# The one-hot for the gates' low part: from VectorE's tensor_scalar to a scaled copy on ScalarE

## The chip, the cores and the metric

The kernel runs on one core of a Trainium2 chip. The metric is the device time of one execution in microseconds; several executions are timed and their median is compared. Five engines with queues of their own take part: TensorE (PE; PEld is its weight load), VectorE (DVE), ScalarE (ACT), GpSimd (POOL) and SyncE (SP, which issues the loads). Each executes its own queue in order; between engines the order comes from semaphores alone.

## The reference, cut to what matters

One decoder layer over 256 tokens of width 1024: modulated RMSNorm, two kinds of attention, an output projection, then PEER, which is the part that this change touches:

```python
def chunk(hc):                       # 128 tokens
    q = (hc @ wq).reshape(T, 8, 2, 128)
    s1, s2 = ...                     # scores against 2 x 128 sub-keys
    v1, i1 = lax.top_k(s1, 16); v2, i2 = lax.top_k(s2, 16)
    cand = (v1[..., :, None] + v2[..., None, :]).reshape(T, 8, 256)
    sc, ci = lax.top_k(cand, 16)
    e = i1[ci // 16] * 128 + i2[ci % 16]      # one of 128 x 128 experts
    g = jax.nn.softmax(sc, axis=-1)
    act = gelu(einsum('td,thkd->thk', hc, exp_u[e]))
    return einsum('thk,thkd->td', (g * act), exp_v[e])
```

Each token chooses 8 x 16 = 128 pairs (expert, gate g). The kernel doesn't gather experts: it computes all 16,384 of them densely, and multiplies by a gate matrix that is zero where an expert wasn't chosen.

## The kernel before, in words

**The dense part.** The experts are streamed as 128 blocks of `exp_u` (the U stream) and then 128 blocks of `exp_v`, each 128 x 1024 in float32, into five buffers `raw`. To keep precision each block is split: `high(n)` (ScalarE, L587) copies block n to `hi`, rounded to fp32r, and `low(n)` (VectorE, L1227; for the first 46 blocks GpSimd, L430) writes the rest to `lo`, over `raw`. `u_block(n)` on TensorE multiplies 16 times with `hi` (L871, L872) and 8 times with `lo` (L875), 256 columns each, into one of two banks. `gelu(n)` on ScalarE (L606, L608) reads the bank. There are three `hi` buffers: `high(n)` waits until block n-3 is through TensorE (`block_used`).

**The gates.** A gate matrix for one token is a product of one-hots: the 128 choices of the token lie on the partitions, `oh1` (128 x 128) has a one at the first index of each choice, `oh2g` has the gate's value at the second index. TensorE's `gates(g)` (L886) makes a group of four tokens, so 64 groups in all. A gate is kept as a sum of two float16 parts, high and low, so `oh2g` has two 128 x 128 tiles for each token and `gates(g)` issues 4 x 2 matmuls of 128 columns. `chosenT` holds, with the choices on the partitions, first index (0), second index (1), high part (2) and low part (3) for every token.

`onehots(g)` on VectorE makes for each of the four tokens one `oh1` (L1236) and two `oh2g` (L1239), twelve instructions, and counts up `onehot_ready`. The buffers are double: group g waits until `gates(g-2)` is done.

**Where the gates go.** Four banks hold gate groups in turn. Each group has three readers. For the blocks that are already through gelu, `gate_acts(g)` on VectorE (L1251) multiplies into `act`. For the blocks still to come, `keep_gates(g)` on ScalarE (L615) copies the gates to `act`'s place, and `late(n)` on VectorE (L1259) multiplies them with `gelu_out` when block n is there. `late(n)` waits for `keep_gates(n-53)`.

**The order around the change.** One turn of the loop belongs to one block, n, and the queues are written out by hand. In the stretch with gates (n from 52 to 115) they are:

- TensorE: `gates(n-52)`, `u_block(n)`.
- ScalarE: `high(n+1)`, `gelu(n-1)`, `keep_gates(n-54)`.
- VectorE: `onehots(n-51)`, `late(n-1)`, `gate_acts(n-53)`, `low(n+2)`.

VectorE's `low(n+2)` waits for ScalarE's `high(n+2)`, which stands in ScalarE's next turn. `low(n)` is wanted by the last eight matmuls of `u_block(n)`. After the stretch come the remaining U blocks without gates, and the V stream, whose order the change leaves alone.

Ahead of the loop, VectorE copies the transposed choices to `chosenT`, rounds the gate to float16 (`part_h`, L1276) and subtracts for the low part (L1277). These steps are linked: each waits for the one before.

Of the kernel before, what the change touches and what calls it, by code (L numbers as in the profile page):

```python
# [15 lines left out]
P = 128  # L16
D = 1024
SEQ = 256
# [25 lines left out]
GATE_AT = 52  # L44
GT = 4
NG = SEQ // GT
GP = 2
# [9 lines left out]
ALU = mybir.AluOpType  # L57
ACT = mybir.ActivationFunctionType
# [14 lines left out]
def hybrid_peer_layer(nc, x, c_col, rel_t, w_ada, cols, b_row, lam, final_g,  # L73
                      w_in, w_out, wq, keys_t, u_t, v_b, out):
    base = (nc.sbuf_base + 31) // 32 * 32
    with ExitStack() as ctx:
        ctx.enter_context(nc.sbuf_tensor("arena", [P, 52900], F32))

        def at(name, word, shape, dt=F32):
            return nc.alloc_sbuf_tensor_at(name, shape, dt, offset=base + 4 * word)  # L80
# [6 lines left out]
        RAW0, X0, M0, G20, S0 = 40960, 45056, 47104, 51200, 52224  # L87
# [63 lines left out]
        gelu_out = at("gelu_out", M0 + 1024, [P, 2, SEQ])  # L151
        part_h = at("part_h", M0, [P, SEQ], F16)
        chosenT = at("chosenT", M0 + 1536, [P, 4, SEQ])
        oh1 = at("oh1", M0 + 2560, [P, 2, GT, KEYS], F16)
        oh2g = at("oh2g", M0 + 3072, [P, 2, GT, GP, KEYS], F16)
        iota_h = at("iota_h", S0 + 320, [P, P], F16)
# [7 lines left out]
        def sm(name, shape):  # L164
# [66 lines left out]
            sem, ("gate_max", "gate_exp", "chosen_ready", "cT_ready", "cT_out"))  # L231
        high_ready, pool_low, vector_low, block_used, act_out, late_act = map(
            sem, ("high_ready", "pool_low", "vector_low", "block_used", "act_out", "late_act"))
        onehot_ready, gates_ready, gates_used, gates_out = map(
            sem, ("onehot_ready", "gates_ready", "gates_used", "gates_out"))
        wh_ready, wl_ready, peer_ready, x2_ready, final_ready = map(
            sem, ("wh_ready", "wl_ready", "peer_ready", "x2_ready", "final_ready"))

# [48 lines left out]
        def s_bank(g):  # L287

            return (4, 5, 2, 3)[g % 4]


        def gated_before(n):

            return GT * min(max(n - GATE_AT, 0), NG)

        def g_bank(g):
            return (6, 7, 2, 3)[g % 4]
# [136 lines left out]
        def _(sc):  # L434
# [148 lines left out]
            def high(n):  # L583
                sc.wait_ge(raw_full[n % RAW], 16 * (n // RAW + 1))
                if n >= HI:
                    sc.wait_ge(block_used, n - HI + 1)
                nc.scalar.activation(hi_t[:, n % HI, :], raw[n % RAW][:, :], ACT.Copy).then_inc(high_ready, 1)  # L587
# [9 lines left out]
            def gelu(n):  # L597

                before = gated_before(n)
                sc.wait_ge(block_used, n + 1)  # L600
                if n == GATE_AT:
                    sc.wait_ge(cT_out, TT)
                if before:
                    if n >= GATE_AT + 3:
                        sc.wait_ge(late_act, n - GATE_AT - 2)
                    last = nc.scalar.activation(gelu_out[:, n % 2, 0:before], bank[4 + n % 2][:, 0:before], ACT.Gelu)  # L606
                if before < SEQ:
                    last = nc.scalar.activation(act[:, n, before:SEQ], bank[4 + n % 2][:, before:SEQ], ACT.Gelu)  # L608
                last.then_inc(act_out, 1)

            def keep_gates(g):

                n = GATE_AT + g + 1
                sc.wait_ge(gates_used, g + 1)
                nc.scalar.activation(act[:, n:BLOCKS, g * GT:(g + 1) * GT],  # L615
                                     bank[g_bank(g)].rearrange("p (k j) -> p j k", k=GT)[:, n:BLOCKS, :],
                                     ACT.Copy).then_inc(gates_out, 1)

            def whigh(j):

                if j == 0:
                    sc.wait_ge(gates_out, NG)
                if j == 2:
                    sc.wait_ge(late_act, BLOCKS - 1 - GATE_AT)
                if j >= WS:
                    sc.wait_ge(block_used, BLOCKS + j - WS + 1)
                nc.scalar.activation(wsplit[:, j % WS, 0, :], act[:, j, :], ACT.Copy).then_inc(wh_ready, 1)  # L627

            for n in range(1, STREAM):
                if HI <= n + 1 < STREAM:  # L630
                    high(n + 1)
                if n <= BLOCKS:
                    gelu(n - 1)
                if 0 <= n - 2 - GATE_AT < NG:
                    keep_gates(n - 2 - GATE_AT)
                if n == EXP_AT:
                    for t in range(TT):
                        sc.wait_ge(gate_max, t + 1)
                        nc.scalar.activation(gate[:, t, :, :], gate[:, t, :, :], ACT.Exp).then_inc(gate_exp, 1)
                if n + 1 >= BLOCKS and n + 1 < STREAM:  # L640
                    whigh(n + 1 - BLOCKS)
# [9 lines left out]
        def _(pe):  # L651
# [36 lines left out]
            def mod_row(src, brow, half, dst):  # L688

                cols = slice(half * 512, half * 512 + 512)  # L690
                nc.tensor.matmul(dst, ones[:, :], src[:, cols], start=True, stop=False)
                return nc.tensor.matmul(dst, ones[0:1, :], brow[0:1, cols], start=False, stop=True)
# [141 lines left out]
            for g in range(LISTS // 2):  # L834
# [3 lines left out]
                if g == 5:  # L838
                    pe.wait_ge(acc_ready, 4)
                    pe.wait_ge(g2row_in, 16)  # L840
                    for half in range(2):
                        last = mod_row(acc_g2, brow2, half, bank[half])
                    last.then_inc(rows_ready, 1)
            pe.wait_ge(loaded["keys"], 16)
            for g in range(TT * LISTS // 4):
# [5 lines left out]
                for e in range(4):  # L851
                    l = 4 * four + e
                    last = nc.tensor.matmul(bank[s_bank(g)][:, e * P:(e + 1) * P], qT[:, l, t * P:(t + 1) * P],
                                            keys[:, l, :], start=True, stop=True)
# [23 lines left out]

            def gates(g):

                pe.wait_ge(onehot_ready, g + 1)
                if g >= 4:
                    pe.wait_ge(gates_out, g - 3)
                for k in range(GT):
                    for e in range(GP):
                        last = nc.tensor.matmul(bank[g_bank(g)][:, k * KEYS:(k + 1) * KEYS], oh1[:, g % 2, k, :],  # L886
                                                oh2g[:, g % 2, k, e, :], start=(e == 0), stop=(e == GP - 1))
                last.then_inc(gates_ready, 1)
# [36 lines left out]
            for n in range(BLOCKS):  # L925
                if n == TURN_AT:
                    pe.wait_ge(chosen_ready, 1)
                    for t in range(TT):
                        for k in range(3):
                            last = nc.tensor.transpose(bank[6 + t][:, k * P:(k + 1) * P], chosen[:, t, k, :],  # L930
                                                       ident[:, :])
# [10 lines left out]
        def _(ve):  # L942
# [3 lines left out]
            def link(ins):  # L946

                steps[0] += 1
                ins.then_inc(v_step, 1)
                ve.wait_ge(v_step, steps[0])  # L950
# [279 lines left out]
            def onehots(g):  # L1230

                if g >= 2:
                    ve.wait_ge(gates_ready, g - 1)
                for k in range(GT):
                    tok = g * GT + k
                    nc.vector.tensor_scalar(oh1[:, g % 2, k, :], iota_h[:, :], chosenT[:, 0, tok:tok + 1], None,  # L1236
                                            ALU.is_equal)
                    for e in range(GP):
                        last = nc.vector.tensor_scalar(oh2g[:, g % 2, k, e, :], iota_h[:, :],  # L1239
                                                       chosenT[:, 1, tok:tok + 1], chosenT[:, 2 + e, tok:tok + 1],  # L1240
                                                       ALU.is_equal, ALU.mult)
                last.then_inc(onehot_ready, 1)

            def gate_acts(g):
# [9 lines left out]
            def late(n):  # L1254

                before = gated_before(n)
                ve.wait_ge(act_out, n + 1)
                ve.wait_ge(gates_out, min(n - GATE_AT, NG))
                nc.vector.tensor_tensor(act[:, n, 0:before], gelu_out[:, n % 2, 0:before], act[:, n, 0:before], ALU.mult  # L1259
                                        ).then_inc(late_act, 1)  # L1260
# [14 lines left out]
            ve.wait_ge(cT_out, TT)  # L1275
            link(nc.vector.tensor_copy(part_h[:, :], chosenT[:, 2, :]))  # L1276
            link(nc.vector.tensor_tensor(chosenT[:, 3, :], chosenT[:, 2, :], part_h[:, :], ALU.subtract))  # L1277
            for n in range(POOL_LOW, STREAM):
                if n == GATE_AT - 2:
                    onehots(0)  # L1280
                if 0 < n + 1 - GATE_AT < NG:
                    onehots(n + 1 - GATE_AT)
                if GATE_AT < n - 1 < BLOCKS:
                    late(n - 1)
                if 0 <= n - 1 - GATE_AT < NG:
                    gate_acts(n - 1 - GATE_AT)
                if n + 2 < STREAM:
                    low(n + 2)
                if n + 2 == BLOCKS + 1:
                    ve.wait_ge(late_act, BLOCKS - 2 - GATE_AT)  # L1290
                    wlow(0)
                if n == BLOCKS:
                    ve.wait_ge(late_act, BLOCKS - 1 - GATE_AT)
                if n + 2 > BLOCKS and n + 2 < STREAM:
                    wlow(n + 2 - BLOCKS)
# [70 lines left out]
```

## Time and profile before

| | |
|---|---|
| median of 3 executions | 1081.65 us (1081.54 to 1083.75) |
| the profiled execution | 1080.8 us |
| its span, first to last instruction | 1079.0 us |
| TensorE busy | 969.2 us (90%) |
| VectorE busy | 803.7 us (74%) |
| ScalarE busy | 493.5 us (46%) |
| GpSimd busy | 279.7 us (26%) |
| mean granted TensorE clock | 0.975 of full speed |

A time below is microseconds from the span's start. A row of the timeline gives the start of an instruction, or of a run of equal ones (x8), and how long it or the run lasted. Successive instructions of an engine overlap at their ends, so the step from one start to the next is shorter than a duration. What stands in brackets is idle time of the engine just before the row, and the instruction that ended it. The stretch that holds the gates lies between 420.94 and 681.61, the starts of the first and the last gate group on TensorE.

### The profile page before, as it was taken

The numbers are of one execution on the slowest core, as the hardware profiler recorded it, in microseconds if no ns is written. First come the engines' busy times: TensorE is split into PE (matmuls) and PEld (weight loads), VectorE is DVE, ScalarE is ACT, GpSimd is POOL, SyncE is SP. The second block draws the span as 40 slices with busy tenths as digits, with TensorE's granted clock in tenths as the row PEclk, the third lists the DMA queues.
The fourth block names the chain that finished last, engine by engine and source line by source line (L and its number), as shares of the span: only waits on it lengthen the run. The fifth ranks groups of instructions, "written<-read, shape, count | busy, mean of one in ns | idle before, by whom it ended". The sixth has DMA issues, their size and how long they took to land.

```text
span 1079.0 us, 17486 instructions
## 1 busy us (share of the span) xinstructions
PE 969.2 (90%) x6674; PEld 880.5 (82%) x6674; DVE 803.7 (74%) x1869; ACT 493.5 (46%) x865; POOL 279.7 (26%) x138
## 2 busy tenths in 40 slices
PE   2299899799999999988888888999999999999996
PEld 2299768698999999888878777998888888888884
DVE  4936779751999997999999999755555555555555
ACT  5345442444444454444443333445555444444553
POOL 5575528394999980000000000000000000000000
PEclk9599999899999999999999999999999999999998
DMA  9893554702565555444444344556666666666663
GB/s 296 275 352 137 234 232 198 312 1 98 180 189 165 187 163 175 138 137 127 129 125 130 118 122 125 150 182 192 193 193 194 195 193 195 195 195 193 192 193 105
DMA packets 58166, 191.64 MB, mean 178 GB/s; under 512 B 4946, under 2 KB 23522, under 8 KB 56932
## 3 DMA queue, kind: packets, MB, share of 16 engines
q1 hardware_dynamic: 58018, 190.50, 54.5%
q8 instruction: 53, 0.87, 0.3%
q14 instruction: 29, 0.24, 0.1%
q0 software_dynamic: 64, 0.03, 0.0%
q10 hardware_dynamic: 2, 0.00, 0.0%
HBM read 189.44 MB, written 1.07 MB: 177 GB/s over the span
## 4 chain that ended last, share of the span: by engine, by line
PE 59%; DVE 32%; POOL 4%; issue 2%; ACT 2%; DMA 1%; SPq 0%; DVEq 0%; ACTq 0%
PE banks L895 21%; PE banks L902 11%; DVE oh2g L1239 9%; DVE lo L1227 7%; PE banks L716 5%; DVE acc L958 5%; PE banks L875 5%; PE banks L872 4%; PE banks L871 4%; DVE oh L1236 4%; POOL lo L430 4%; DVE act L1251 2%; PE banks L725 2%; PE banks L713 1%; DMA sc_w<-in_w_ada 1%
## 5 line engine op out<-in xcount | busy, mean ns | idle before, releaser
L1227 DVE TENSOR_TENSOR lo<-raw,hi 128x1024 fp32r<-128x1024 f32 x210 | 266.6, 1269 | 157.7 <-ACT hi L587 157.6
L587 ACT ACTIVATE hi<-raw 128x1024 fp32r<-128x1024 f32 x256 | 270.4, 1056 | 169.7 <-PE banks L902 167.9
L871 PE MATMUL banks<-h2r,hi 128*128 128x256 f32 x1024 | 256.2, 288 | 0.0
L895 PE MATMUL banks<-hi,wsplit 128*128 128x512 f32 x1024 | 253.2, 390 | 0.5 <-DVE wsplit L1264 0.5
L872 PE MATMUL banks<-h2r,hi 128*128 128x256 f32 x1024 | 250.8, 283 | 0.0
L895 PEld LDWEIGHTS banks<-hi,wsplit 128*128 128x128 f32 x1024 | 192.3, 188 | 40.4 <-issue 0.7
L872 PEld LDWEIGHTS banks<-h2r,hi 128*128 128x128 f32 x1024 | 196.6, 192 | 0.0
L871 PEld LDWEIGHTS banks<-h2r,hi 128*128 128x128 f32 x1024 | 195.9, 191 | 0.0
L1239 DVE TENSOR_SCALAR oh2g<-iota_h,chosenT 128x128 f16<-128x128 f16 x512 | 155.6, 432 | 0.0
L875 PE MATMUL banks<-h2r,lo 128*128 128x256 f32 x1024 | 144.0, 284 | 3.4 <-POOL lo L430 3.4
L902 PE MATMUL banks<-lo,wsplit 128*128 128x512 f32 x512 | 137.1, 389 | 0.0
L875 PEld LDWEIGHTS banks<-h2r,lo 128*128 128x128 f32 x1024 | 132.0, 192 | 4.2 <-POOL lo L430 4.2
L430 POOL TENSOR_TENSOR lo<-raw,hi 128x1024 fp32r<-128x1024 f32 x46 | 129.4, 2839 | 20.5 <-ACT hi L587 20.1
L902 PEld LDWEIGHTS banks<-lo,wsplit 128*128 128x128 f32 x512 | 96.2, 188 | 19.9
L1236 DVE TENSOR_SCALAR oh<-iota_h,chosenT 128x128 f16<-128x128 f16 x256 | 95.0, 371 | 0.0
L606 ACT ACTIVATE gelu_out<-banks 128x256 f32<-128x256 f32 (+32 forms) x75 | 22.0, 294 | 126.7 <-PE banks L875 126.7
L608 ACT ACTIVATE act<-banks 128x256 f32<-128x256 f32 (+31 forms) x116 | 37.4, 323 | 84.1 <-PE banks L875 84.1
L886 PE MATMUL banks<-oh2g,oh 128*128 128x128 f16 x512 | 39.7, 221 | 37.9 <-DVE oh2g L1239 37.9
L886 PEld LDWEIGHTS banks<-oh2g,oh 128*128 128x128 f16 x512 | 28.7, 98 | 50.2 <-DVE oh2g L1239 50.0
L423 POOL TENSOR_TENSOR win_low<-win,high 128x1024 fp32r<-128x1024 f32 x24 | 59.3, 2491 | 40.1 <-ACT high L458 40.1
L1264 DVE TENSOR_TENSOR wsplit<-act,wsplit 128x256 fp32r<-128x256 f32 x128 | 53.5, 418 | 0.4 <-ACT wsplit L627 0.4
L627 ACT ACTIVATE wsplit<-act 128x256 fp32r<-128x256 f32 x128 | 51.2, 400 | 0.0
(169 smaller groups left out, 1073.4 us busy)
## 6 DMA issues: line engine op xcount, KB each, us to landing
raw<-in_u_t SPq DMA_DIRECT2D x128, 512.0 KB, 3.6
raw<-in_v_b SPq DMA_DIRECT2D x128, 512.0 KB, 3.7
win<-in_w_in SPq DMA_DIRECT2D x8, 1024.0 KB, 11.9
g_w<-in_w_ada SPq DMA_DIRECT2D x2, 4096.0 KB, 15.0
wq<-in_wq SPq DMA_DIRECT2D x2, 4096.0 KB, 13.6
sh_w<-in_w_ada SPq DMA_DIRECT2D x4, 1024.0 KB, 11.9
sc_w<-in_w_ada SPq DMA_DIRECT2D x4, 1024.0 KB, 12.1
win<-in_w_in SPq DMA_DIRECT2D x1, 4096.0 KB, 19.1
```

The lines of the kernel that those rows point to most:

```text
L423: nc.gpsimd.tensor_tensor(low_of[name][:, :, c], full[name][:, :, c], high_slot(w)[:, :, e * P:(e + 1) * P].bitcast(F32), ALU.subtract).th ...
L430: nc.gpsimd.tensor_tensor(lo_t[n % RAW][:, :], raw[n % RAW][:, :], hi_t[:, n % HI, :].bitcast(F32), ALU.subtract).then_inc(pool_low, 1)
L587: nc.scalar.activation(hi_t[:, n % HI, :], raw[n % RAW][:, :], ACT.Copy).then_inc(high_ready, 1)
L871: nc.tensor.matmul(dst, w, h2r[:, 0, c, :], start=(c == 0), stop=False)
L872: nc.tensor.matmul(dst, w, h2r[:, 1, c, :], start=False, stop=False)
L875: last = nc.tensor.matmul(dst, lo_t[n % RAW][:, c * P:(c + 1) * P], h2r[:, 0, c, :], start=False, stop=(c == DC - 1))
L886: last = nc.tensor.matmul(bank[g_bank(g)][:, k * KEYS:(k + 1) * KEYS], oh1[:, g % 2, k, :], oh2g[:, g % 2, k, e, :], start=(e == 0), stop= ...
L895: nc.tensor.matmul(bank[2 * t + half][:, :], wsplit[:, j % WS, e, t * P:(t + 1) * P], hi_t[:, n % HI, half * 512:half * 512 + 512], start= ...
L902: last = nc.tensor.matmul(bank[2 * t + half][:, :], wsplit[:, j % WS, 0, t * P:(t + 1) * P], lo_t[n % RAW][:, half * 512:half * 512 + 512] ...
L1227: nc.vector.tensor_tensor(lo_t[n % RAW][:, :], raw[n % RAW][:, :], hi_t[:, n % HI, :].bitcast(F32), ALU.subtract).then_inc(vector_low, 1)
L1236: nc.vector.tensor_scalar(oh1[:, g % 2, k, :], iota_h[:, :], chosenT[:, 0, tok:tok + 1], None, ALU.is_equal)
L1239: last = nc.vector.tensor_scalar(oh2g[:, g % 2, k, e, :], iota_h[:, :], chosenT[:, 1, tok:tok + 1], chosenT[:, 2 + e, tok:tok + 1], ALU.is ...
```

## The change

VectorE makes one of the two `oh2g` tiles of a token, the high one. The low one is made by a new function on ScalarE, `onehot_low(g)`: four copies of 128 x 128, float16 to float16, each scaled by a per-partition number read from `chosenT[:, 3, tok]`, which now holds the ratio of low part to high part. `gates(g)` waits for the new semaphore `onehot_rest` in place of `onehot_ready`; on ScalarE `onehot_low(g)` waits for `onehot_ready`. Ahead of the loop four linked instructions on VectorE are new; they make the ratio.

```diff
+            def onehot_low(g):
+
+                sc.wait_ge(onehot_ready, g + 1)
+                for k in range(GT):
+                    tok = g * GT + k
+                    last = nc.scalar.activation(oh2g[:, g % 2, k, 1, :], oh2g[:, g % 2, k, 0, :], ACT.Copy,
+                                                scale=chosenT[:, 3, tok:tok + 1])
+                last.then_inc(onehot_rest, 1)
...
                     gelu(n - 1)
+                if 0 <= n + 1 - GATE_AT < NG:
+                    onehot_low(n + 1 - GATE_AT)
                 if 0 <= n - 2 - GATE_AT < NG:
                     keep_gates(n - 2 - GATE_AT)
...
             def gates(g):
 
-                pe.wait_ge(onehot_ready, g + 1)
+                pe.wait_ge(onehot_rest, g + 1)
...
-                    for e in range(GP):
-                        last = nc.vector.tensor_scalar(oh2g[:, g % 2, k, e, :], iota_h[:, :],
-                                                       chosenT[:, 1, tok:tok + 1], chosenT[:, 2 + e, tok:tok + 1],
-                                                       ALU.is_equal, ALU.mult)
+                    last = nc.vector.tensor_scalar(oh2g[:, g % 2, k, 0, :], iota_h[:, :],
+                                                   chosenT[:, 1, tok:tok + 1], chosenT[:, 2, tok:tok + 1],
+                                                   ALU.is_equal, ALU.mult)
...
             link(nc.vector.tensor_tensor(chosenT[:, 3, :], chosenT[:, 2, :], part_h[:, :], ALU.subtract))
+            link(nc.vector.tensor_copy(chosenT[:, 2, :], part_h[:, :]))
+            link(nc.vector.tensor_scalar(gate_inv[:, :], chosenT[:, 2, :], 1.0e-30, None, ALU.max))
+            link(nc.vector.reciprocal(gate_inv[:, :], gate_inv[:, :]))
+            link(nc.vector.tensor_tensor(chosenT[:, 3, :], chosenT[:, 3, :], gate_inv[:, :], ALU.mult))
```

So ScalarE's turn becomes `high(n+1)`, `gelu(n-1)`, `onehot_low(n-51)`, `keep_gates(n-54)`. On ScalarE's queue, early in the stretch with gates, before (L587 is `high`, L606 and L608 are the two halves of `gelu`, L615 is `keep_gates`; line numbers of the changed kernel are one higher there):

```order
L606 ACTIVATE gelu_out<-banks 128x8 [waits block_used]
L608 ACTIVATE act<-banks 128x248
L615 ACTIVATE act<-banks 128x74x4 [waits gates_used]
L587 ACTIVATE hi<-raw_101 128x1024 [waits block_used,raw_full2]
L606 ACTIVATE gelu_out<-banks 128x12 [waits late_act,block_used]
L608 ACTIVATE act<-banks 128x244
```

and in the changed kernel (L625 is `onehot_low`):

```order
L607 ACTIVATE gelu_out<-banks 128x8 [waits block_used]
L609 ACTIVATE act<-banks 128x248
L625 ACTIVATE oh2g<-oh2g,chosenT 128x128 [waits onehot_ready]
L625 ACTIVATE oh2g<-oh2g,chosenT 128x128 x3
L616 ACTIVATE act<-banks 128x74x4 [waits gates_used]
L588 ACTIVATE hi<-raw_101 128x1024 [waits block_used,raw_full2]
```

The four copies stand behind `gelu` and ahead of `keep_gates` and of the next `high`, and the first of them waits for VectorE. On VectorE's queue, in the middle of the same stretch, before (L1259 is `late`, L1251 `gate_acts`, L1227 `low`, L1236 and L1239 the one-hots):

```order
L1259 TENSOR_TENSOR act<-gelu_out,act 128x112 [waits gates_out,act_out]
L1251 TENSOR_TENSOR act<-banks,act 128x81x4 [waits act_out,gates_ready]
L1227 TENSOR_TENSOR lo_107<-raw_102,hi 128x1024 [waits high_ready]
L1236 TENSOR_SCALAR oh_127<-iota_h,chosenT 128x128 [waits gates_ready]
L1239 TENSOR_SCALAR oh2g<-iota_h,chosenT 128x128 x2
```

and in the changed kernel:

```order
L1270 TENSOR_TENSOR act<-gelu_out,act 128x112 [waits gates_out,act_out]
L1262 TENSOR_TENSOR act<-banks,act 128x81x4 [waits act_out,gates_ready]
L1239 TENSOR_TENSOR lo_107<-raw_102,hi 128x1024 [waits high_ready]
L1248 TENSOR_SCALAR oh_128<-iota_h,chosenT 128x128 [waits gates_ready]
L1250 TENSOR_SCALAR oh2g<-iota_h,chosenT 128x128
```

The order and the waits stay; the second `oh2g` of each token is gone (the last two rows come four times in a turn).

## Rows read from the trace of the kernel before

**Rows 1.** Windows: the gate stretch; busy us (count) by engine, clock, DMA, GB/s.
```profile
420.94:681.61 260.67, 222.72 (x2018) 210.54 (x2016) 260.67 (x941) 107.40 (x250) 0.00 (x0) 1.00 0.42 128
```
**Rows 2.** Waits from 421 to 682: who waited for whom, us, times, longest.
```profile
PE banks L886 <- DVE oh2g L1239: 37.9, 59, 0.9
```
**Rows 3.** Timeline, VectorE: start, us, instruction; around the first one-hots.
```profile
413.87 1.22 DVE L1227 TENSOR_TENSOR lo<-raw,hi 128x1024 fp32r<-128x1024 f32 x1 [1.66 <-ACT hi L587]
415.01 0.25 DVE L1236 TENSOR_SCALAR oh<-iota_h,chosenT 128x128 f16<-128x128 f16 x1
415.17 0.53 DVE L1239 TENSOR_SCALAR oh2g<-iota_h,chosenT 128x128 f16<-128x128 f16 x2
...
417.00 0.53 DVE L1239 TENSOR_SCALAR oh2g<-iota_h,chosenT 128x128 f16<-128x128 f16 x2
...
419.63 1.23 DVE L1227 TENSOR_TENSOR lo<-raw,hi 128x1024 fp32r<-128x1024 f32 x1 [0.96 <-ACT hi L587]
```
**Rows 4.** Timeline, VectorE, late in the stretch: `late` in two turns.
```profile
676.77 0.69 DVE L1259 TENSOR_TENSOR act<-gelu_out,act 128x240 f32<-128x240 f32 x1
...
681.19 0.69 DVE L1259 TENSOR_TENSOR act<-gelu_out,act 128x244 f32<-128x244 f32 x1
```
**Rows 5.** Timeline, TensorE: the first two gate groups and the last one.
```profile
420.95 0.62 PE L886 MATMUL banks<-oh2g,oh 128*128 128x128 f16 x8
...
424.33 0.62 PE L886 MATMUL banks<-oh2g,oh 128*128 128x128 f16 x8
...
681.61 0.62 PE L886 MATMUL banks<-oh2g,oh 128*128 128x128 f16 x8 [0.88 <-DVE oh2g L1239]
```
**Rows 6.** Timeline, ScalarE, start of the stretch.
```profile
418.55 1.05 ACT L587 ACTIVATE hi<-raw 128x1024 fp32r<-128x1024 f32 x1
421.14 0.38 ACT L608 ACTIVATE act<-banks 128x256 f32<-128x256 f32 x1 [1.55 <-PE banks L875]
...
427.97 0.38 ACT L608 ACTIVATE act<-banks 128x252 f32<-128x252 f32 x1
428.23 0.43 ACT L615 ACTIVATE act<-banks 128x300 f32<-128x300 f32 x1
428.53 1.07 ACT L587 ACTIVATE hi<-raw 128x1024 fp32r<-128x1024 f32 x1
```
**Rows 7.** Timeline, VectorE and ScalarE: a handover, and `keep_gates` with the next `high`.
```profile
641.98 0.82 DVE L1251 TENSOR_TENSOR act<-banks,act 128x420 f32<-128x420 f32 x1
...
642.84 0.25 ACT L615 ACTIVATE act<-banks 128x92 f32<-128x92 f32 x1 [1.08 <-DVE act L1251]
...
678.02 0.22 ACT L615 ACTIVATE act<-banks 128x60 f32<-128x60 f32 x1 [1.23 <-DVE act L1251]
678.14 1.05 ACT L587 ACTIVATE hi<-raw 128x1024 fp32r<-128x1024 f32 x1
```
**Rows 8.** Timeline, ScalarE: eight copies scaled by a per-partition operand (L478).
```profile
14.56 3.29 ACT L478 ACTIVATE sh_w<-sh_w,cact 128x256 f32<-128x256 f32 x8
```
**Rows 9.** Groups by form, ScalarE: count | busy us, mean ns | idle before.
```profile
L478 ACT ACTIVATE sh_w<-sh_w,cact 128x256 f32<-128x256 f32 x32 | 13.2, 494 | 3.4 <-DMA sh_w<-in_w_ada 3.4
...
L606 ACT ACTIVATE gelu_out<-banks 128x252 f32<-128x252 f32 x1 | 0.4, 380 | 1.6 <-PE banks L875 1.6
...
L606 ACT ACTIVATE gelu_out<-banks 128x132 f32<-128x132 f32 x1 | 0.3, 281 | 1.7 <-PE banks L875 1.7
```
**Rows 10.** Timeline, VectorE: a short reciprocal, and the `low`s behind the linked steps.
```profile
395.69 0.25 DVE L1221 RECIPROCAL gsum<-gsum 128x16 f32<-128x16 f32 x1
...
405.00 0.43 DVE L1277 TENSOR_TENSOR chosenT<-chosenT,part_h 128x256 f32<-128x256 f32 x1
405.46 1.22 DVE L1227 TENSOR_TENSOR lo<-raw,hi 128x1024 fp32r<-128x1024 f32 x1
408.11 1.23 DVE L1227 TENSOR_TENSOR lo<-raw,hi 128x1024 fp32r<-128x1024 f32 x1 [1.42 <-ACT hi L587]
```
**Rows 11.** Chain that ended last, around block 48: start, us, what.
```profile
411.51 0.96 PE banks L875 x8
```
**Rows 12.** Windows: two stretches with a partly idle TensorE, columns as in Rows 1.
```profile
160.00:164.00 4.00, 3.43 (x18) 3.43 (x19) 3.83 (x8) 4.00 (x4) 1.60 (x1) 0.64 0.95 401
...
392.00:396.00 4.00, 2.75 (x23) 2.68 (x23) 3.86 (x5) 1.33 (x2) 4.00 (x3) 1.00 0.38 116
```

More of the change, by code:

```diff
@@ L153, in hybrid_peer_layer @@
         chosenT = at("chosenT", M0 + 1536, [P, 4, SEQ])
+        gate_inv = at("gate_inv", M0 + 256, [P, SEQ])
         oh1 = at("oh1", M0 + 2560, [P, 2, GT, KEYS], F16)
@@ L233, in hybrid_peer_layer @@
             sem, ("high_ready", "pool_low", "vector_low", "block_used", "act_out", "late_act"))
-        onehot_ready, gates_ready, gates_used, gates_out = map(
-            sem, ("onehot_ready", "gates_ready", "gates_used", "gates_out"))
+        onehot_ready, onehot_rest, gates_ready, gates_used, gates_out = map(
+            sem, ("onehot_ready", "onehot_rest", "gates_ready", "gates_used", "gates_out"))
         wh_ready, wl_ready, peer_ready, x2_ready, final_ready = map(
```

## The prediction, made before the changed kernel ran

> **What bounds the kernel now.** I read the windows first. In the stretch with gates, 260.67 us long, VectorE is busy all of it, TensorE 222.72 us and ScalarE only 107.40 us [rows 1]. The waits then say who is late: TensorE waits for the one-hots at 59 of its 64 groups, 37.9 us in all [rows 2]. From the first to the last gate group there are 63 turns [rows 5], so a turn takes 260.67 / 63 = 4.14 us on average; late in the stretch, from `late` to `late`, it takes 681.19 - 676.77 = 4.42 us [rows 4]. TensorE alone could do 424.33 - 420.95 = 3.38 us: its first turn, in which it waited for nothing [rows 5]. So VectorE's work sets the turn, and it is right to ask what leaves it. Outside this stretch the change touches only the linked steps ahead of the loop.
>
> **What is taken from VectorE.** Between the end of a `low` (413.87 + 1.22 = 415.09) and the end of the twelve one-hots behind it (417.00 + 0.53 = 417.53) lie 2.44 us [rows 3], or 0.61 for a token. The step from an `oh1` to the `oh2g` is 415.17 - 415.01 = 0.16 us [rows 3], which leaves 0.45 for two `oh2g`, 0.225 each. A turn loses four of them, 0.90 us, and its one-hots take 4 x (0.16 + 0.225) = 1.54 us. Were nothing else changed, the late turn would be 4.42 - 0.90 = 3.52 us.
>
> **What ScalarE gets.** Four copies of 128 elements with a per-partition scale. The nearest row has the same kind of operand: eight such copies of 256 elements took 3.29 us [rows 8], one of them 0.494 [rows 9], so the step is (3.29 - 0.494) / 7 = 0.40 us. What 128 elements fewer save I take from two `gelu` rows: (380 - 281) / 120 = 0.83 ns an element [rows 9], 0.106 us. That gives 0.294 us a copy and 1.18 for four; the last is done 0.39 after its start (0.494 - 0.106). Bounds: from below, a step without the operand, the 0.26 us of a 252-element copy (428.23 - 427.97) [rows 6] less 0.10 for the size, 0.16 us; from above, the 0.40 itself, if the smaller tile saved nothing. I take 0.294, since operand and step are those of [rows 8].
>
> The Trainium skill, in "ScalarE: Activation LUTs" (section "What ACT_TABLE_LOAD costs"), gives an ACTIVATE with immediates 186 ns + 0.833 ns per element, 93 ns more for each pointer operand, and an overlap of 93 ns between successive ones. [Rows 8] agree, by which 256 elements would step by 0.40 us; for 128 the page's figures give an estimate of 0.293 us, and the total would be the same as mine. The same page's "Rules for kernel authors" tell to use VectorE, not ScalarE, for a multiplication; for the single operation the numbers above bear it out (0.294 against 0.225).
>
> **Where the copies stand.** This decides. In ScalarE's queue `onehot_low(n-51)` stands behind `gelu(n-1)` and ahead of `keep_gates(n-54)` and `high(n+2)`. It waits for VectorE's `onehots(n-51)` of the same turn. Behind it wait: TensorE, for the low one-hots; VectorE's `late(n-1)`, for `keep_gates(n-54)`; and VectorE's `low(n+2)`, for `high(n+2)`. Before, `keep_gates` and `high` were served while VectorE was at its one-hots, and VectorE never waited in the stretch. Now ScalarE can't reach them until VectorE has finished the one-hots, and VectorE can't reach the next one-hots until ScalarE has made `high`. That is a closed loop through two queues, once for each turn:
>
> - `high` ends, `low` starts: 418.55 + 1.05 = 419.60 to 419.63 [rows 3, 6], 0.03 us.
> - `low`, with no queue ahead of it: 1.23 [rows 3].
> - eight one-hots: 1.54.
> - VectorE to ScalarE: 641.98 + 0.82 = 642.80 to 642.84 [rows 7], 0.04.
> - four copies: 1.18.
> - `keep_gates`, from its start to the next `high`: 428.53 - 428.23 = 0.30 with 300 elements [rows 6], 678.14 - 678.02 = 0.12 with 60 [rows 7]; 0.21 on average.
> - `high`: 1.05 [rows 6].
>
> The sum is 5.07 us without and 5.28 us with `keep_gates`. The second way round, through `late` and `gate_acts`, is shorter even late, when these are longest: 1.54 + 0.04 + 1.18 + 0.22 (`keep_gates`) [rows 7] and the rest of VectorE's turn, 4.42 - 2.44 = 1.98, with handovers about 5.0. TensorE, 3.38, is inside, and so is `gelu`: ScalarE comes to it while VectorE is at `low` and the one-hots.
>
> **The sum.** Group 0 is hidden: its one-hots are done long before, and the copies start when ScalarE has issued `gelu(50)`, at 418.55, where `high(53)` stood [rows 6]. `high(53)` moves to 418.55 + 1.18 = 419.73, `low(53)` to 420.81, `onehots(1)` end at 423.58, and the copies for group 1 start at 423.6. From there to group 63 are 62 turns: the first two without a `keep_gates`, 2 x 5.07 = 10.1, and 60 x 5.28 = 316.8. So the last copies start at 750.5 and end at 750.5 + 3 x 0.294 + 0.39 = 751.8. The last gate group, on TensorE at 681.61 before [rows 5], comes at 751.8: 70.2 us later. Behind it TensorE bounds the rest as before, so nothing is given back.
>
> The four linked steps ahead of the loop: three ordinary ones of 256 elements, up to 0.43 + 0.04 each [rows 10], and a reciprocal of 256, for which the trace has only 0.25 us with 16 elements [rows 10]; between 0.3 and 16 times that, 4.0. Together 1.7 to 5.4 us, by which `low(48)` moves from 405.46 to a start at 407.2 to 410.9 and an end of at most 412.1. TensorE wants it at about 411.5 [rows 11], and the next `low` has 1.42 us of idle time ahead of it [rows 10]. So this costs 0, at most 0.7 us.
>
> The profiled execution was 1080.8 us, 1.8 more than its span and 0.85 below the median of 1081.65. 1080.8 + 70.2 = **1151.0 us**.
>
> **The rivals.**
>
> *The relief reaches the end (faster).* If VectorE were a whole turn ahead of ScalarE, the copies would find their one-hots ready, nobody would wait for them, and the turn would be bounded by TensorE's 3.38 and VectorE's 3.52 at most, say 3.42: 63 x (4.14 - 3.42) = 45 us less, 1036. For it: ScalarE has over half of the stretch free [rows 1], and the buffers are double. Against it: to be ahead VectorE must have passed `low(n+2)`, whose `high` stands behind the copies in an in-order queue. It decides itself at the point whether `high(n+2)` can run before `onehots(n-51)` end; by the queues it can't. 4%.
>
> *The copies are cheap.* With 0.16 us a copy the loop shortens by 0.54, to 4.53 and 4.74 us: start of group 1 at 423.1, the last copies from 716.6 to about 717.3, 36 us later than before, 1117. For it: float16 in and out, half of the bytes of [rows 8]. Against: what made [rows 8] slow is the operand, not the bytes. 9%.
>
> *The copies don't shrink.* At 0.40 the loop is 0.42 longer: 62 x 0.42 = 26 us more, 1177. Against it: the slope in [rows 9]. 4%.
>
> *TensorE's clock falls.* TensorE would idle 5.28 - 3.38 = 1.9 us in each turn. The granted clock stayed at full in 392 to 396, with 2.75 of 4 us busy, yet averaged 0.64 in 160 to 164, just behind a thin stretch [rows 12]. At 1.2 GHz for good a turn of TensorE takes up to 2 x 3.38 = 6.76 us: 62 x 1.48 = 92 more, 1243; a fall in single turns costs nothing while the turn stays under 5.28. 4%.
>
> *It changes nothing.* Should the handovers hide so that the turn stays near 4.14, the time is 1081 to 1084. Nothing in the rows makes these sums meet; 2%.
>
> **How the numbers follow.** My forecast, 1151 give or take 10 us (0.15 us a turn), has 77%; the rivals have the rest. The range takes in the cheap copies below and, above, most of the way to copies that don't shrink: 1117 to 1170. A measurement of this kernel can tell about 0.2%, 2 us. Faster by more: 4%, the first rival. Within: 2%. Slower by more: 94%.
>
> **What the profile of after would show.** VectorE no longer busy through the stretch: some 1.2 us or more of idle time ahead of `late` in each turn, released by ScalarE's `keep_gates`, and a little ahead of `low`, released by `high`; about 3.4 us busy of 5.3. The four copies stepping by about 0.29 us. TensorE waiting some 1.9 us a turn for ScalarE's `oh2g`. Turns of 5.1 to 5.4 us, longest early, shrinking with `keep_gates`. The last gate group near 752. The linked steps without a wait of TensorE. Wrong would be: copies stepping by under 0.2 us; a turn under 4.6 us; VectorE still without idle time, which would mean that the loop isn't closed as I read it; or a granted clock under 1.00 in the stretch.

## The result, and the profile after

| | before | after |
|---|---|---|
| median | 1081.68 us (1081.54 to 1083.75) | 1151.57 us (1150.7 to 1153.06) |
| profiled execution, span | 1080.8, 1079.0 us | 1150.84, 1149.0 us |
| ratio after to before | | 1.0643, 95% interval 1.0624 to 1.0661 |

The changed kernel is 6.4% slower; 1151.0 us was forecast. The page of the changed kernel, its part on busy time:

```profile
PE 976.2 (85%) x6674; PEld 887.1 (77%) x6674; DVE 760.5 (66%) x1617; ACT 560.6 (49%) x1121; POOL 279.2 (24%) x138
```

VectorE did lose work, 803.7 us before and 760.5 now, and the kernel got longer by more than that. The stretch with gates shows it, in the windows of the changed kernel (columns as in rows 1):

```profile
420.94:751.60 330.66, 227.98 (x2021) 215.25 (x2019) 216.87 (x688) 172.17 (x500) 0.00 (x0) 0.98 0.33 102
```

330.66 us in place of 260.67, VectorE busy for 216.87 of it and no longer all along [rows 1]. No engine is busy throughout, so none of them sets the time by its work alone. The waits of that stretch:

```profile
ACT oh2g L625 <- DVE oh2g L1250: 158.1, 63, 2.6
PEld banks L898 <- ACT oh2g L625: 115.4, 63, 2.0
PE banks L898 <- ACT oh2g L625: 102.8, 63, 1.8
DVE act L1270 <- ACT act L616: 98.6, 61, 1.7
DVE lo L1239 <- ACT hi L588: 16.5, 36, 2.8
```

ScalarE waits for VectorE's one-hots in 63 turns (2.5 us each), VectorE waits for ScalarE in 61 (`late`, L1270, for `keep_gates`, L616) and in 36 more places for `high`. Two engines that wait for each other in every turn point to a closed loop; the experiments test it. TensorE's wait for one-hots, 37.9 us before [rows 2], is 102.8 now. The chain that ended last, one turn of it in the middle of the stretch (start, us, what):

```profile
584.63 0.96 ACT hi L588
585.59 0.02 issue
585.62 1.23 DVE lo L1239
586.84 0.17 DVE oh L1248
587.01 0.22 DVE oh2g L1250
...
588.16 0.23 DVE oh2g L1250
588.40 0.02 issue
588.42 0.03 ACT oh2g L625
...
588.73 0.97 ACT oh2g L625 x3
589.70 0.21 ACT act L616
589.91 0.96 ACT hi L588
```

From `high` to `high` the chain goes through `low`, eight one-hots, the four copies and `keep_gates`, and never touches TensorE: 589.91 - 584.63 = 5.28 us.

### The profile page after: what moved, and what is told of

Its sections match the earlier page's. It is cut to its first block, busy times and chain, and to the rows that moved or that the text cites. A ratio compares the mean times of both kernels' runs of the same rounds, so it can differ in the third digit from the quotient of the medians.

```text
span 1149.0 us, 17490 instructions
## 1 busy us (share of the span) xinstructions
PE 976.2 (85%) x6674; PEld 887.1 (77%) x6674; DVE 760.5 (66%) x1617; ACT 560.6 (49%) x1121; POOL 279.2 (24%) x138
## 4 chain that ended last, share of the span: by engine, by line
PE 56%; DVE 24%; ACT 12%; POOL 3%; issue 3%; DMA 1%; SPq 0%; ACTq 0%; DVEq 0%
PE banks L907 20%; PE banks L914 10%; DVE lo L1239 7%; ACT oh2g L625 6%; DVE oh2g L1250 5%; PE banks L728 5%; ACT hi L588 5%; DVE acc L970 4%; PE banks L887 4%; PE banks L883 4%; PE banks L884 4%; DVE oh L1248 4%; POOL lo L431 3%; PE banks L737 2%; PE banks L725 1%
## 5 line engine op out<-in xcount | busy, mean ns | idle before, releaser
L1239 DVE TENSOR_TENSOR lo<-raw,hi 128x1024 fp32r<-128x1024 f32 x210 | 258.8, 1233 | 171.9 <-ACT hi L588 170.3
L883 PE MATMUL banks<-h2r,hi 128*128 128x256 f32 x1024 | 258.8, 290 | 0.0
L884 PE MATMUL banks<-h2r,hi 128*128 128x256 f32 x1024 | 253.6, 285 | 0.0
L625 ACT ACTIVATE oh2g<-oh2g,chosenT 128x128 f16<-128x128 f16 x256 | 81.7, 389 | 158.1 <-DVE oh2g L1250 158.1
L898 PE MATMUL banks<-oh2g,oh 128*128 128x128 f16 x512 | 39.7, 220 | 102.8 <-ACT oh2g L625 102.8
L1270 DVE TENSOR_TENSOR act<-gelu_out,act 128x256 f32<-128x256 f32 (+32 forms) x75 | 23.5, 313 | 106.3 <-ACT act L616 99.3
L1250 DVE TENSOR_SCALAR oh2g<-iota_h,chosenT 128x128 f16<-128x128 f16 x256 | 79.0, 309 | 0.0
L1248 DVE TENSOR_SCALAR oh<-iota_h,chosenT 128x128 f16<-128x128 f16 x256 | 63.7, 249 | 0.0
```

The costliest lines, as they stand in the source:

```text
L625: last = nc.scalar.activation(oh2g[:, g % 2, k, 1, :], oh2g[:, g % 2, k, 0, :], ACT.Copy, scale=chosenT[:, 3, tok:tok + 1])
L883: nc.tensor.matmul(dst, w, h2r[:, 0, c, :], start=(c == 0), stop=False)
L884: nc.tensor.matmul(dst, w, h2r[:, 1, c, :], start=False, stop=False)
L1239: nc.vector.tensor_tensor(lo_t[n % RAW][:, :], raw[n % RAW][:, :], hi_t[:, n % HI, :].bitcast(F32), ALU.subtract).then_inc(vector_low, 1)
L1250: last = nc.vector.tensor_scalar(oh2g[:, g % 2, k, 0, :], iota_h[:, :], chosenT[:, 1, tok:tok + 1], chosenT[:, 2, tok:tok + 1], ALU.is_equ ...
```

## The experiments

One theory stands against four rivals. Mine: the copies lie on a loop through the two in-order queues of ScalarE and VectorE. The rivals: that a multiplication is simply too dear on ScalarE, that the wait of `late`, the longest of VectorE's in the trace, is the cause, that the handovers cost, or that TensorE's wait for the low one-hots does.

**The copies one turn later.** They stay on ScalarE, with the same operands, but behind `high`, for one-hots that VectorE made in the turn before.

```diff
                 if HI <= n + 1 < STREAM:
                     high(n + 1)
+                if 0 <= n - GATE_AT < NG:
+                    onehot_low(n - GATE_AT)
                 if n <= BLOCKS:
                     gelu(n - 1)
-                if 0 <= n + 1 - GATE_AT < NG:
-                    onehot_low(n + 1 - GATE_AT)
```

> The four copies stay on ScalarE, but stand one turn later: behind high(n+1) and ahead of gelu(n-1), for the group that TensorE takes in this turn. Their one-hots were made in VectorE's turn before. Closed-loop theory: no wait goes round within a turn any more, so the turn falls to the larger of TensorE's 3.38 us and VectorE's 3.0 to 3.5; 63 turns of about 3.42 instead of 4.14 give 45 us less than before, 1036 us, at most 1045 if phases rub. ScalarE needs 0.97 + 1.18 + 0.3 + 0.2, about 2.7 us a turn, and has room. Rival, the copies are too dear for ScalarE wherever they stand (or disturb VectorE): still slower than before, over 1082 us.

Measured: 1034.41 us (1033.78 to 1035.29), ratio to the kernel before 0.956, 95% interval 0.9539 to 0.958. The changed kernel's work, in another order, is 4.4% faster than the kernel before and 10% faster than the changed one. Its stretch with gates, in the windows, its waits there, and four gate groups on TensorE's timeline:

```profile
420.90:634.40 213.50, 213.50 (x2018) 210.28 (x2016) 209.14 (x690) 174.29 (x500) 0.00 (x0) 1.00 0.50 157
```
```profile
ACT gelu_out L607 <- PE banks L887: 34.0, 57, 0.9
ACT oh2g L625 <- DVE oh2g L1250: 3.5, 7, 0.6
DVE lo L1239 <- ACT hi L588: 2.7, 12, 0.4
```
```profile
420.94 0.62 PE L898 MATMUL banks<-oh2g,oh 128*128 128x128 f16 x8
424.32 0.62 PE L898 MATMUL banks<-oh2g,oh 128*128 128x128 f16 x8
...
624.02 0.62 PE L898 MATMUL banks<-oh2g,oh 128*128 128x128 f16 x8
627.53 0.62 PE L898 MATMUL banks<-oh2g,oh 128*128 128x128 f16 x8
```

TensorE is busy for all of 213.50 us, and the turns take its 3.38 us, but for the last five, which take 3.50 to 3.54 (627.53 - 624.02 = 3.51). VectorE is busy without a pause from 600 to 634, and 3.52 is what the prediction worked out for its late turn. Almost all of the waiting that remains is ScalarE's for TensorE. ScalarE carries the same copies and waits 34 us besides. So the copies are not too dear for ScalarE; what cost the time was their place.

**The copies behind `keep_gates`.** Same turn, one step down: `late` no longer waits behind them, `high` still does.

```diff
-                if 0 <= n + 1 - GATE_AT < NG:
-                    onehot_low(n + 1 - GATE_AT)
                 if 0 <= n - 2 - GATE_AT < NG:
                     keep_gates(n - 2 - GATE_AT)
+                if 0 <= n + 1 - GATE_AT < NG:
+                    onehot_low(n + 1 - GATE_AT)
```

> The copies of the same group, moved behind keep_gates but still ahead of the next high. Closed-loop theory: only keep_gates leaves the loop (0.30 to 0.12 us, 0.21 on average, in 60 turns): 12.6 us less than the changed kernel, about 1139 us, turns of 5.07 us all along, and VectorE's wait of some 99 us moves from late to low. Rival, the wait that the trace shows, late for keep_gates, is itself the cause: it is gone here, VectorE's turn falls to some 3.5 us, and the time to 1040 to 1060 us.

Measured: 1137.46 us (1137.45 to 1140.6), 14.1 us under the changed kernel. The waits of its stretch:

```profile
ACT oh2g L625 <- DVE oh2g L1250: 145.3, 63, 2.6
DVE lo L1239 <- ACT hi L588: 108.1, 63, 2.8
```

`late` has left the list, and VectorE waits nearly as long as before: 108.1 us, all of it at `low`, in place of 98.6 + 16.5 = 115.1 at both. VectorE's longest wait in the trace of the changed kernel was not the cause: it only lay ahead of the one that is, `low` for `high`. What was gained is about `keep_gates`' own time, 12.6 us by the sum. The copies in two successive turns, on ScalarE's timeline:

```profile
524.39 1.27 ACT L625 ACTIVATE oh2g<-oh2g,chosenT 128x128 f16<-128x128 f16 x4 [2.27 <-DVE oh2g L1250]
...
529.46 1.28 ACT L625 ACTIVATE oh2g<-oh2g,chosenT 128x128 f16<-128x128 f16 x4 [2.27 <-DVE oh2g L1250]
```

529.46 - 524.39 = 5.07 us, the sum without `keep_gates`.

**A constant as scale.** The low parts of the gates are then not the right ones; all else is as in the changed kernel.

```diff
                     last = nc.scalar.activation(oh2g[:, g % 2, k, 1, :], oh2g[:, g % 2, k, 0, :], ACT.Copy,
-                                                scale=chosenT[:, 3, tok:tok + 1])
+                                                scale=0.00048828125)
```

> The changed kernel with a constant as the scale of the copies in place of the per-partition ratio (the low parts of the gates are then not the right ones). Closed-loop theory: every copy is wholly on the loop, so what one saves is paid back four times a turn. By the trace's unscaled forms a copy steps by about 0.20 us instead of 0.294: 4 x 0.093 = 0.37 us a turn, 62 turns, 23 us less than the changed kernel, about 1128 us. Rival, the handovers between the engines are what costs, not the copies: within 4 us of 1151.

Measured: 1126.96 us (1125.92 to 1127.88), 24.6 us under the changed kernel. Groups of ScalarE, of this kernel and then of the changed one, and on this kernel's timeline the four copies of a turn with the `keep_gates` behind them:

```profile
L625 ACT ACTIVATE oh2g<-oh2g 128x128 f16<-128x128 f16 x256 | 58.0, 297 | 157.0 <-DVE oh2g L1250 157.0
```
```profile
L625 ACT ACTIVATE oh2g<-oh2g,chosenT 128x128 f16<-128x128 f16 x256 | 81.7, 389 | 158.1 <-DVE oh2g L1250 158.1
```
```profile
523.26 0.91 ACT L625 ACTIVATE oh2g<-oh2g 128x128 f16<-128x128 f16 x4 [2.51 <-DVE oh2g L1250]
524.08 0.34 ACT L616 ACTIVATE act<-banks 128x228 f32<-128x228 f32 x1
```

A copy is 92 ns shorter without the per-partition operand, and steps by (524.08 - 523.26) / 4 = 0.205 us; 4 x 0.092 x 62 = 23 us. What a copy saves comes back 4 x 62 = 248 times, as it must where nothing hides it. The idle time ahead of the copies stays at 157 us: it isn't slack, it is the other half of the loop.

**The relief alone.** Nobody makes the low one-hot; TensorE's second matmul reads the first one again, so the low parts are left out of the result.

```diff
-                if 0 <= n + 1 - GATE_AT < NG:
-                    onehot_low(n + 1 - GATE_AT)
...
-                pe.wait_ge(onehot_rest, g + 1)
+                pe.wait_ge(onehot_ready, g + 1)
...
                         last = nc.tensor.matmul(bank[g_bank(g)][:, k * KEYS:(k + 1) * KEYS], oh1[:, g % 2, k, :],
-                                                oh2g[:, g % 2, k, e, :], start=(e == 0), stop=(e == GP - 1))
+                                                oh2g[:, g % 2, k, 0, :], start=(e == 0), stop=(e == GP - 1))
```

> The relief of VectorE alone: the second one-hot isn't made by anybody, TensorE's second matmul of each pair reads the first one-hot again (the low parts of the gates are left out of the result), and TensorE waits for VectorE as before. Closed-loop theory: the price of the first rival, 1036 us (63 turns of about 3.42 us), TensorE without waits in most turns. Rival, something else than VectorE bounds the stretch: well above 1045.

Measured: 1033.6 us (1032.61 to 1034.28). This is what it is worth to take four of its twelve one-hots (0.90 of 2.44 us) from VectorE when nobody has to make them, and the first experiment comes within 0.8 us of it with the copies made.

**The copies alone.** The kernel before, VectorE still making both one-hots, plus four copies at the changed kernel's place into a tile that nobody reads.

```diff
+            def spare_copies(g):
+
+                sc.wait_ge(onehot_ready, g + 1)
+                for k in range(GT):
+                    tok = g * GT + k
+                    nc.scalar.activation(spare[:, k, :], oh2g[:, g % 2, k, 0, :], ACT.Copy,
+                                         scale=chosenT[:, 3, tok:tok + 1])
...
+                if 0 <= n + 1 - GATE_AT < NG:
+                    spare_copies(n + 1 - GATE_AT)
                 if 0 <= n - 2 - GATE_AT < NG:
                     keep_gates(n - 2 - GATE_AT)
```

> The kernel before, VectorE still making both one-hots, plus four copies of the same kind on ScalarE at the same place and with the same wait, into a spare tile that nobody reads; TensorE waits for VectorE as before. Closed-loop theory: the same loop with 2.44 us of one-hots in place of 1.54: turns of 6.18 us, 0.90 x 62 = 56 us over the changed kernel, less 1.3 at the end, about 1206 us. Rival, TensorE's wait for the low one-hots is what costs: nobody waits for these copies, and the time stays at 1082 to 1090 us.

Measured: 1208.26 us (1204.51 to 1209.84), ratio to the kernel before 1.1157. Nobody waits for these copies, nor does TensorE, and they cost 126 us. Two rows of its ScalarE timeline, and two of the changed kernel's at this place:

```profile
525.57 1.28 ACT L625 ACTIVATE spare<-oh2g,chosenT 128x128 f16<-128x128 f16 x4 [3.40 <-DVE oh2g L1250]
...
531.78 1.28 ACT L625 ACTIVATE spare<-oh2g,chosenT 128x128 f16<-128x128 f16 x4 [3.40 <-DVE oh2g L1250]
```
```profile
524.90 1.28 ACT L625 ACTIVATE oh2g<-oh2g,chosenT 128x128 f16<-128x128 f16 x4 [2.51 <-DVE oh2g L1250]
...
530.21 1.28 ACT L625 ACTIVATE oh2g<-oh2g,chosenT 128x128 f16<-128x128 f16 x4 [2.52 <-DVE oh2g L1250]
```

A turn is 531.78 - 525.57 = 6.21 us, 0.90 over the changed kernel's 530.21 - 524.90 = 5.31. What costs is ScalarE standing still in a queue whose next instruction VectorE wants, not any use of what the copies write.

## Why the prediction was right, step by step

**What leaves VectorE.** 0.90 us a turn was forecast; the copies-alone kernel, with twelve one-hots, has turns 0.90 us longer than the changed one with eight. The price of the relief alone, 1036, was 2.4 us too high (1033.6): I took 3.42 us a turn, and in that kernel TensorE's 3.38 held all along, also where VectorE was to need 3.52.

**The price of a copy.** Forecast 0.294 us by the eight copies of [rows 8] and the slope of [rows 9]. The four copies in two turns early in the stretch, with the `high` behind them, on ScalarE's timeline of the changed kernel:

```profile
423.97 1.28 ACT L625 ACTIVATE oh2g<-oh2g,chosenT 128x128 f16<-128x128 f16 x4 [2.08 <-DVE oh2g L1250]
425.16 1.04 ACT L588 ACTIVATE hi<-raw 128x1024 fp32r<-128x1024 f32 x1
...
429.04 1.28 ACT L625 ACTIVATE oh2g<-oh2g,chosenT 128x128 f16<-128x128 f16 x4 [2.57 <-DVE oh2g L1250]
```

425.16 - 423.97 = 1.19 us for four, 1.18 forecast. Float16 in and out bought nothing. By the Trainium skill, "ScalarE: Activation LUTs", section "What ACT_TABLE_LOAD costs", the estimate for a copy's step is 0.293 us, and 0.200 for one with an immediate scale; the trace agrees, with 0.30 here and 0.205 in the kernel with a constant scale.

The lower bound of this price rests on a wrong reading: the row at 427.97 [rows 6], which I called a copy, is the second half of `gelu`, and it reads a bank. The copy from `oh2g` to `oh2g` without the operand stepped by 0.205 us, not by 0.16, and the kernel with it took 1126.96 us, where the rival of the cheap copies gave 1117.

**The loop.** 429.04 - 423.97 = 5.07 us without `keep_gates`, forecast 5.07; 589.91 - 584.63 = 5.28 us in the middle, by the chain above, forecast 5.28. The last turn:

```profile
745.17 1.28 ACT L625 ACTIVATE oh2g<-oh2g,chosenT 128x128 f16<-128x128 f16 x4 [2.52 <-DVE oh2g L1250]
...
750.35 1.28 ACT L625 ACTIVATE oh2g<-oh2g,chosenT 128x128 f16<-128x128 f16 x4 [2.52 <-DVE oh2g L1250]
```

5.18 us; 5.19 was the sum with a short `keep_gates`. From group 1 to group 63 it is 750.35 - 423.97 = 326.38 us, forecast 326.9. The experiments move three of its terms singly (`keep_gates` taken out, the operand taken out of the copies, four one-hots put back in), and one opens the loop. All four times follow the sum within 3 us. `low`, `high` and the handovers weren't moved; they rest on the rows.

**Where VectorE waits.** I expected some 1.2 us or more ahead of `late` and a little ahead of `low`. The first is 98.6 / 61 = 1.6 us, the second 0.2 in the middle and nothing at the end. The end of the stretch, ScalarE's `high` and VectorE's `gate_acts` and `low`:

```profile
746.46 1.05 ACT L588 ACTIVATE hi<-raw 128x1024 fp32r<-128x1024 f32 x1
```
```profile
746.98 0.62 DVE L1262 TENSOR_TENSOR act<-banks,act 128x452 f32<-128x452 f32 x1
747.54 1.23 DVE L1239 TENSOR_TENSOR lo<-raw,hi 128x1024 fp32r<-128x1024 f32 x1
```

`low` starts 0.03 us behind the end of `high` (746.46 + 1.05 = 747.51), as it does in the middle (585.59 to 585.62 in the chain), so the way through `high` still sets the turn. VectorE has no idle time there only because `gate_acts` lasts that long: the way through `late` and `gate_acts` has become about as long as the one through `high`, where I had called it shorter, about 5.0 against 5.19. It changes no number here, but shortening only the way through `high` would give next to nothing there (not tried).

**The steps ahead of the loop.** On VectorE's timeline:

```profile
405.84 0.29 DVE L1289 CAST chosenT<-part_h 128x256 f32<-128x256 f16 x1
...
406.49 1.75 DVE L1291 RECIPROCAL gate_inv<-gate_inv 128x256 f32<-128x256 f32 x1
...
408.74 2.36 DVE L1239 TENSOR_TENSOR lo<-raw,hi 128x1024 fp32r<-128x1024 f32 x2
```

2.90 us, inside the 1.7 to 5.4 forecast, and TensorE doesn't wait: the two `low`s behind them run without a pause and have caught up by the next.

**The sum.** TensorE's gate groups 62 and 63 in the changed kernel:

```profile
746.50 0.62 PE L898 MATMUL banks<-oh2g,oh 128*128 128x128 f16 x8 [1.63 <-ACT oh2g L625]
751.68 0.62 PE L898 MATMUL banks<-oh2g,oh 128*128 128x128 f16 x8 [1.64 <-ACT oh2g L625]
```

The last is at 751.68, forecast 751.8, against 681.61 before [rows 5]: 70.07 us later, and the span is 70.0 us longer, so nothing was given back behind the stretch. A little of that closeness is luck: this execution was already 0.38 us late ahead of the change (`gelu` of one block at 403.60, at 403.22 before), and the turns took 0.5 us less than forecast.

**What was wrong.** I wrote that a granted clock under 1.00 in the stretch would speak against me, and priced a permanent fall at up to 6.76 us a turn. The clock did fall, in single turns, and the time came out as forecast; the last section has it. TensorE's wait for ScalarE's one-hots was 102.8 / 63 = 1.6 us a turn, where I wrote some 1.9; nothing rests on it.

## What to carry to other kernels

Before work is moved to an engine with free time, write down what that engine's queue holds behind it: in an in-order queue a wait is paid by everything behind the waiting instruction, and if one of those is what the awaited engine needs next, the two engines run one after the other. Feed the moved work with data of the turn before, so that its wait is over when the queue reaches it: the same instructions at another place made 1034 us out of 1152. And of several waits in a trace the longest need not be the one that binds; add up each loop, and ask which one stays when that wait is gone.

## What the hardware showed beside

The clock of TensorE fell in three turns early in the stretch of the changed kernel. The windows of two neighbouring stretches of 5 us (columns as in rows 1), and the gate groups there on TensorE's timeline:

```profile
435.00:440.00 5.00, 3.54 (x32) 3.34 (x32) 3.26 (x11) 2.49 (x8) 0.00 (x0) 1.00 0.34 102
440.00:445.00 5.00, 4.20 (x27) 4.21 (x28) 3.26 (x11) 2.49 (x8) 0.00 (x0) 0.67 0.30 102
```
```profile
440.80 0.62 PE L898 MATMUL banks<-oh2g,oh 128*128 128x128 f16 x8 [1.83 <-ACT oh2g L625]
446.16 0.62 PE L898 MATMUL banks<-oh2g,oh 128*128 128x128 f16 x8 [0.33 <-ACT oh2g L625]
451.52 0.62 PE L898 MATMUL banks<-oh2g,oh 128*128 128x128 f16 x8 [1.82 <-ACT oh2g L625]
```

In each of the three turns ahead of the fall TensorE had idled 1.5 to 1.8 us. The granted clock of the 5 us is 0.67, a mean over both levels, 1.2 and 2.4 GHz, since it changed within them. The slow turn used 1.5 us more, and the wait for the next group shrank by as much, from 1.83 to 0.33; from group to group it is 5.36 us either way. Slack in front of a wait swallows a slower clock. With longer idle times, in the kernel with the copies alone, the mean over the whole execution was 0.936, against 0.975 in the kernel before; here too the turns follow the loop. Why it fell in some turns and stayed at full in most, at equal gaps, these runs don't settle.
